# One closing barrier per stage, u loaded before the stage ends, and weight conversions moved from VectorE to ScalarE in the drain of the delta rule

### Which function is being tuned?

```python
u = rms_norm(h, mix_norm_gain)
proj = u @ w_in                      # 1024 -> 3592 columns
aq, ak, av, dqkv, dgate, da, db = split(proj)
o_att = rms_norm(chunked_rel_attention(aq, ak, av, ...))   # 64-token chunks, 9 chunks of band
dq, dk, dv = split(silu(causal_conv4(dqkv)))
o_dn = rms_norm(gated_delta_rule(dq, dk, dv, decay, beta)) * silu(dgate)
h = h + concat([o_att, o_dn]) @ w_out
h = h + square(relu(rms_norm(h) @ w_ff1)) @ w_ff2
```

### What does the change do?

Three edits. A stage now registers one barrier and one clearing of all its semaphores, whatever the number of groups. The buffers of u are one pair of tiles that lives through both stages; the first two super-blocks for the attention are loaded into it in the drain, before the weight pieces 2 to 11, and not at the start of the attention stage. The 24 instructions that convert the 12 weight pieces run on ScalarE (a Copy with a scale per partition), at the end of a step's list, and not on VectorE.

```diff
         def sems(stack, names):
             got = [nc.alloc_semaphore(name=f"s_{n}_{len(made)}") for n in names.split()]
             if stack is not root:
-                stack.callback(nc.all_engine_barrier)
-                stack.callback(nc.clear_and_free_semaphores, got)
+                if id(stack) not in owned:
+                    owned[id(stack)] = []
+                    stack.callback(nc.all_engine_barrier)
+                    stack.callback(nc.clear_and_free_semaphores, owned[id(stack)])
+                    stack.callback(owned.pop, id(stack))
+                owned[id(stack)].extend(got)
             return got
...
+            uA = [SB(s12, f"uA{i}", [128, 8, 512], BF16) for i in range(2)]
...
-                uT = [SB(s1, f"uT{i}", [128, 8, 512], BF16) for i in range(2)]
+                uT = uA
...
                 def act_deep(e):
...
+                    def weight_in(w):
+                        if w == 0:
+                            e.wait_ge(s_pj, len(ITEMS))
+                            e.wait_ge(s_pco, NSB)
+                        e.wait_ge(s_al[w % 2], 16 * (w // 2 + 1))
+                        c0 = (512, 1024, 0)[w // 4]
+                        for i in range(2):
+                            kt = 2 * (w % 4) + i
+                            m = e.activation(out=WinA[:, kt, c0:c0 + 512], in_=xTq[w % 2][:, i, :], func=AF.Copy, scale=mg[:, kt:kt + 1])
+                        m.then_inc(s_ac, 1)
...
                                 scales(hs // 4 - 1)
+                            if a in WEIGHT:
+                                weight_in(WEIGHT[a])
                             if a in COPY:
                                 keep(COPY[a])
...
                 def dve_deep(e):
...
-                            m = e.tensor_scalar(out=WinA[:, kt, c0:c0 + 512], in0=xTq[w % 2][:, i, :], scalar1=mg[:, kt:kt + 1], scalar2=None, op0=ALU.mult)
...
-                            if a in WEIGHT:
-                                weight_in(WEIGHT[a])
...
                 def sp_deep(e):
...
                                 load_weight(0)
                                 load_weight(1)
+                            if a == 16 * NSB + 2:
+                                e.wait_ge(s_pj, len(ITEMS))
+                                e.wait_ge(s_pco, NSB)
+                                e.wait_ge(s_us, 16 * (NSB - SPRE + 1))
+                                for j in range(2):
+                                    e.dma_start(out=uA[j][:], in_=u_keep[j]).then_inc(s_ua, 16)
                             if a in WEIGHT and WEIGHT[a] + 2 < 12:
                                 e.wait_ge(s_ac, WEIGHT[a] + 1)
                                 load_weight(WEIGHT[a] + 2)
-                    e.wait_ge(s_us, 16 * (NSB - SPRE + 1))
+                    e.wait_ge(s_ua, 32)
...
-                        if p == 0 and kind == ("k" if j < 2 else "q"):
-                            e.wait_ge(s_ul[j % 2], 16 * (j // 2 + 1))
+                        if p == 0 and kind == "q" and j >= 2:
+                            e.wait_ge(s_ul[j % 2], 16 * (j // 2))
...
-                    load_u(0)
-                    load_u(1)
                     for w in range(3):
                         load_weight(w)
```

More of the change, by code:

```diff
@@ L48, in build_program @@
     made = []
+    owned = {}
     with root:
@@ L235, in role @@
                 s_us = sems(s1, "us")[0]
+                s_ua = sems(s1, "ua")[0]
                 s_al, s_ac = pair(s1, "al"), sems(s1, "ac")[0]
@@ L942, in masks @@
                                         in1=mg.unsqueeze(2).to_broadcast([128, 8, 8]), op=ALU.mult).then_inc(s_mk, 1)
[L944 to L951, removed]
-                            m = e.tensor_scalar(out=WinA[:, kt, c0:c0 + 512], in0=xTq[w % 2][:, i, :], scalar1=mg[:, kt:kt + 1], scalar2=None, op0=ALU.mult)
-                        m.then_inc(s_ac, 1)
                     for hs in HALVES:
@@ L1208, in role @@
             W1a = SB(s13, "W1a", [128, 8, 3072], BF16)
-            uA = [SB(s13, f"uA{i}", [128, 8, 512], BF16) for i in range(2)]
             W2e = SB(s13, "W2e", [128, 16 - nown, D], BF16)
```

### What did one profiled run look like?

The page is one execution under the profiler, slowest core; times in us unless marked ns, Lnnn a source line. Parts: engine busy times, 40 slices in busy tenths (PEclk is TensorE's granted clock), DMA queues, the critical chain, the costliest instruction groups (busy, mean ns, idle before and its releaser), DMA issues. The chain is left out here.

```text
span 1686.0 us, 47605 instructions; the slowest of 8 cores (1525.8 to 1686.0 us)
## 1 busy us (share of the span) xinstructions
PE 1407.8 (84%) x17288; PEld 855.2 (51%) x17288; DVE 820.4 (49%) x1521; ACT 871.0 (52%) x1562; POOL 653.2 (39%) x970
## 2 busy tenths in 40 slices
PE   0588888888889888899999864688888499999998
PEld 0245555555555555555555543234444286676663
DVE  1438676767676776766566897123335200000000
ACT  2456666676766666667656653355454252342220
POOL 2434334433443344434434332686431162343230
PEclk9899999999999999999999885799998699999999
DMA  7634232223321232323110020566558501112101
GB/s 199 233 101 127 77 89 81 73 65 89 91 82 59 89 89 77 98 93 98 31 65 3 27 77 26 188 188 179 184 185 277 211 28 48 41 63 76 40 24 63
DMA packets 56980, 165.92 MB, mean 98 GB/s; under 512 B 6048, under 2 KB 6304, under 8 KB 55712
## 3 DMA queue, kind: packets, MB, share of 16 engines
q1 hardware_dynamic: 56736, 162.70, 30.6%
HBM read 145.90 MB, written 16.78 MB: 96 GB/s over the span
## 5 line engine op out<-in xcount | busy, mean ns | idle before, releaser
L569 PE MATMUL ps<-uT,WW 128*128 128x512 bf16 x1120 | 283.2, 383 | 15.9 <-ACT WW L684 15.9
L1807 POOL TENSOR_TENSOR aT<-rz 128x256 bf16<-128x256 f32 x192 | 117.6, 614 | 198.9 <-ACT rz L1753 198.6
L569 PEld LDWEIGHTS ps<-uT,WW 128*128 128x128 bf16 x1120 | 104.6, 98 | 133.1 <-issue 24.1
L583 PE MATMUL ps<-prw,dgw 128*128 128x512 bf16 x560 | 149.5, 390 | 13.4 <-ACT prw L723 12.0
L732 ACT ACTIVATE thb<-ps 128x512 f32<-128x512 f32 x152 | 90.7, 597 | 135.2 <-PE ps L583 134.7
L623 ACT ACTIVATE ABt<-ps 128x1024 bf16<-128x1024 f32 x128 | 130.8, 1022 | 50.2 <-PE ps L379 33.3
L1753 ACT ACTIVATE rz<-ps 128x256 f32<-128x256 f32 x192 | 73.4, 384 | 118.3 <-PE ps L1694 114.9
L1694 PE MATMUL ps<-nT,W1a 128*128 128x256 bf16 x1152 | 129.1, 275 | 1.3 <-ACT nT L1741 1.3
L1694 PEld LDWEIGHTS ps<-nT,W1a 128*128 128x128 bf16 x1152 | 113.7, 99 | 16.6 <-issue 1.7
L766 DVE TENSOR_TENSOR XY<-ps,XY 128x512 bf16<-128x512 f32 x160 | 109.5, 684 | 18.6 <-PE ps L407 17.7
L1098 POOL COPY prw<-prw 128x3 bf16<-128x3 bf16 x140 | 27.4, 196 | 231.9 <-PE ps L583 231.6
(11 more groups left out here) (258 smaller groups left out, 3505.0 us busy)
## 6 DMA issues: line engine op xcount, KB each, us to landing
xTq<-xsT SPq DMA_DIRECT2D x62, 512.0 KB, 3.9
stgA<-w_ff SPq DMA_DIRECT2D x58, 512.0 KB, 5.5
xtok<-xs SPq DMA_DIRECT2D x56, 512.0 KB, 3.8
cqT<-w_in SPq DMA_DIRECT2D x15, 512.0 KB, 5.6
xTq<-w_in SPq DMA_DIRECT2D x12, 512.0 KB, 3.9
xres<-xs SPq DMA_DIRECT2D x12, 512.0 KB, 6.2
out<-xres SPq DMA_DIRECT2D x12, 512.0 KB, 5.6
hn<-out SPq DMA_DIRECT2D x12, 512.0 KB, 4.9
```

Of the source, the lines that this page charges most:

```text
L569: m = e.matmul(bank[:, 0:512], lhsT=Wc(kt, c0, c0 + 128), rhs=U[:, kt, :], start=(kt == 0), stop=(kt == 7))
L583: m = e.matmul(ps[q % 2][:, 0:512], lhsT=dgw[:, p, j, :], rhs=prw[:, p, j:j + 512], start=(j == 0), stop=(j == 3))
L1807: e.tensor_tensor(out=aT[ob % 2][:, ft, :], in0=rz[z % 2][:], in1=rz[z % 2][:], op=ALU.mult).then_inc(s_aT, 1)
```

### What were the times without the change?

| what | value |
|---|---|
| median time of 3 runs | 1684.42 us (lowest 1684.33) |
| profiled execution | 1687.75 us, span 1686.0 us on core 7 |
| spans of cores 0 to 3 | 1525.8, 1658.0, 1666.8, 1680.1 us |
| spans of cores 4 to 7 | 1530.7, 1650.3, 1671.7, 1686.0 us |
| busy share of core 7: TensorE, VectorE, ScalarE, GpSimd | 84%, 49%, 52%, 39% |
| last store of the attention stage, issue to landing | 2.6 us |
| last store of the kernel, issued 1680.36 us, issue to landing | 2.7 us |

### What did the forecast say?

The prediction took the path of core 7, the slowest, as the bound, with all three places serial on it. Its terms, 9.3 + 6 + 5 = 20 us, brought 1684.4 to 1664 us, range 1656 to 1673 us.

### What happened to the run time?

The kernel now needs 1.1% less time.

The changed kernel takes 1665.4 us (median of 4 runs, 1662.36 to 1668.85), the kernel before 1684.4 us. The ratio is 0.9889 with a 95% interval of 0.987 to 0.9908: 1.1% faster, some 19 us. All times and ratios here leave out the executions in a slower state of the chip, such as one of 1805.7 us of the kernel before.

A forecast was written before the change was run, and what follows sets the result against it.

The forecast's parts named there:

- The barriers: At the three stage ends: dropping 25 barriers with their clearings, 0.37 us each, saves about 9.3 us.
- u loaded ahead of the stage: Attention start: TensorE starts at once, not after 7.6 us; GpSimd then limits, its bias coming sooner, so 6 us saved.
- the way named for a slower kernel: Drain: u transfers delay weight pieces and ScalarE; longer conversions on the chain; about 1690 us, chance of over 2% slower 0.02.
- The drain: Delta rule's end: conversions leave busy VectorE, 10.4 us; the recurrence uses both engines, so about half, 5 us, saved.
- Nothing given back behind: Behind the three places: the feed-forward net is bound by TensorE, so nothing of the gain is lost there.

### Why was the prediction nearly right in its sum, and wrong in the size of one term?

**The main cause.** The kernel gets 19 us faster (1684.4 to 1665.4 us), and the largest part is the barriers at the stage ends. A stage had a barrier of all engines for each of 15, 8 and 5 groups of semaphores, and has one now. With this edit alone the kernel took 1674.0 us (ratio 0.9937), and its gaps at the three stage ends were those of the full change. On core 7 they fell from 7.0 to 1.6, from 6.7 to 3.5 and from 5.7 to 3.8 us, 10.4 us together. No engine computes between the two stages there, so nothing hides them.

**The barriers, forecast 9.3 us, measured 10.4 us: right, and a little small.** The forecast took the cost of a group from two gaps with 15 and 8 groups, 0.37 us each. The 14, 7 and 4 groups that were dropped cost 0.39, 0.45 and 0.46 us each. It left open whether the barrier or the clearing costs. With every barrier kept and the semaphores cleared once, the time did not move (ratio 1.0004), and the first gap fell by 0.7 of 5.4 us only: there a barrier costs 0.34 us, a clearing 0.05. The other two ends give 0.42 and 0.33 us for a barrier. The Trainium skill, on its page "Runtime: NRT & Kernel Launch", section "The ~15µs preamble/postamble breakdown", puts the semaphore round over five engines in the runtime's own barrier at about 355 ns. The barrier between stages of this kernel measures alike, with its 0.33 to 0.42 us.

**u loaded ahead of the stage, forecast 6 us, measured 4.8 and 6.2 us on cores 3 and 7: right in the mechanism, near in size.** TensorE waited 7.6 us for u at the start of the attention (core 7), and now starts at once. The first use of the values was held by a second chain: GpSimd's memsets, the bias, the output weights, three pieces of W1a, and then the memset of PT. That chain moved up by about the 6 us that GpSimd had waited for the bias, and TensorE now waits 3.0 us for it on core 7, against 1.2 before, and 4.2 against 1.1 on core 3. With u loaded at the stage start again, the first values came 3.8 and 4.8 us later on these cores. That the early loads would hold up the weight pieces and ScalarE behind them, one half of the way named for a slower kernel, did not happen: the drain was as long with them as without, within 1.1 us, and the trace shows no idle time of ScalarE ahead of a conversion on these cores.

**The drain (the end of the delta rule, where the recurrence runs without projections), forecast 5 us, measured 1.1 and 2.3 us on cores 3 and 7: the term that was mis-sized.** The reading that VectorE was the busy engine, and that the 24 conversions, 10.4 us, would leave it, held. From 940 to 1020 us on core 7, which holds most of them, it was busy 72.5 us before and 65.4 after, and ScalarE 42.7 and 55.8. The step that failed was to count half of the 10.4 us, with ScalarE's gaps as the room for the work, and nothing for the place of the work in ScalarE's list. That the longer conversions would stand on the chain was named only in the way to a slower kernel, and this half of it came true in part. ScalarE runs its list in order, and the conversion came right ahead of Vn, a copy that TensorE's next product for the state waits for: Vw, VectorE's copy of the same result, was ready, and Vn started 1.12 us later. Over the last nine tiles this delay grew from 1.9 to 7.1 us. The nine intervals between state updates took 108.4 us before and 106.7 after (means of cores 3 and 7). With the same conversions one step later in ScalarE's list they took 101.6 us, and the delay was 2.2 us. So the move was good for 6.8 us of the recurrence, and its place gave 5.1 us of them back. With the conversions cut to 8 of 512 columns, at the first place, they took 102.6 us, so the recurrence's path through TensorE alone is not what holds it at 107.

The Trainium skill, "ScalarE: Activation LUTs", section "What ACT_TABLE_LOAD costs", gives 186 ns plus 0.833 ns per element and 93 ns for an operand read per partition; that makes an estimate of 706 ns for the 512 columns of a conversion with its scale per partition, and the trace agrees, with a minimum of 706 and a median of 712. The Trainium skill, "VectorE: DVE Perf Modes", section "The perf-mode tier table (the rule you actually need)", has a tensor_scalar on fp32 in SBUF at twice the plain rate. No run here shows the rate by itself; the same conversion took 474 ns on VectorE. By these two durations the work grew by half in moving.

**Nothing given back behind, as forecast.** The feed-forward net took 355.1 us on core 7 before and 355.3 after.

**Not forecast: the attention behind its first values.** This stretch was 204.5 and 208.4 us before on cores 3 and 7, and 202.9 and 201.6 after, 1.6 and 6.9 us less, though no edit touches it and it has the same 1544 matmuls. On core 7, where most of this lies, 3.9 us are in its first 206 matmuls, at a higher granted clock; before and after, in the columns us, busy time of TensorE, its weight load, VectorE, ScalarE and GpSimd, granted clock, DMA share and GB/s:

```profile
1110.20:1137.60 27.40, 22.93 (x206) 11.25 (x206) 5.67 (x11) 12.91 (x23) 21.18 (x12) 0.94 0.66 195
```

```profile
1095.60:1119.10 23.50, 21.42 (x206) 10.84 (x206) 5.58 (x11) 12.92 (x23) 21.32 (x12) 1.00 0.65 224
```

On core 3 these matmuls took 2.4 us less and the rest 0.8 us more. Among the profiled executions of all eight kernels, the clock was at its lower level some 15 us behind the first values on three of the four cores 3 and 7 of the two kernels with every barrier kept, and on none of the twelve of the six kernels with one barrier per stage. So a part of this gain may come from the shorter gap; no run separates that from chance.

So the sum of the three forecast terms was 20.3 us, and the three measured are 16.3 us on core 3 (10.4 + 4.8 + 1.1) and 18.9 us on core 7 (10.4 + 6.2 + 2.3). The 1.6 and 6.9 us of the attention came on top in the profiled executions and filled what the drain had missed. That the predicted 1664 us met the measured 1665.4 is luck in this part: one term was too large, one was missing. The measured terms come from one profiled execution of each kernel, and that of the kernel before, with 1687.8 us, was 3.3 us above its median, so they don't add up to the 19 us exactly.

### What carries over to other kernels?

Count the barriers between stages: each is serial time of all engines, and two gaps with different counts give the price of one before anything is changed (0.37 us by this reckoning here, 0.39 to 0.46 us measured). Work moved to an engine with idle time is free only where its place in that engine's list is not ahead of a link of the critical chain; look at what stands right behind it, and put it behind that link. When a prediction's sum is met, still check its terms, since here an over-sized term and a missing one nearly cancelled.

### What did the runs show of the hardware that was not expected?

A barrier of all engines cost 0.34 us at the end of the longest stage (0.42 and 0.33 us at the other two) and the clearing of a group of semaphores 0.05 us (0.02 and 0.13 us). One clearing of all the semaphores of the longest stage fits, with its barrier and the block's own end, into the 1.24 us of the remaining gap.

The same attention code took 199 to 208 us from its first values to its last store on cores 3 and 7, over eight kernels, and its length roughly follows the stage's mean granted clock: 208.4 us at 0.92, 204.5 to 208.3 at 0.94, 202.2 to 205.0 at 0.95, 199.2 to 201.6 at 0.96, 199.8 at 0.97. Of the two levels of 1.2 and 2.4 GHz, a mean of 0.94 is 12% of the time at the lower one. The two kernels with the shorter recurrence (conversions of 8 columns, and conversions one step later) had 202 to 206 us at 0.94 and 0.95, and so gave part of their gain back; the kernel with the barriers alone had 199.2 and 199.8. Whether a shorter drain brings the lower clock, or chance does, stays open: it is one profile for each kernel.
